# Adding the experts' rows into the residual by accumulating gathers

### Which function is being tuned?

```
# t: normalised tokens, gate: weight of each token's two experts, else 0
hid = silu(t @ w_gate[e]) * (t @ w_up[e])         # for each expert e
y   = sum over e of (hid[e] * gate[:, e]) @ w_down[e]
x   = x + g2 * y
out = x * rsqrt(mean(x * x) + 1e-6) * final_g
```

### What was edited?

The gathers write into `x` itself with an addition in the DMA, first one choice for all token tiles, then the other, each behind the first one's landing on the same tile. VectorE waits for both and adds only the PSUM bank, which now holds only the last expert's rows.

```
-FIRST = 3
...
         for c in range(TT):
-            if c < FIRST:
-                dve.wait_ge(fy_in[c], 32)
-                for k in range(2):
-                    link(v.tensor_tensor(x[:, c, :], x[:, c, :], fy[:, c, k, :], ALU.add))
+            dve.wait_ge(fy_in[c], 32)
             if c >= 1:
                 mean_square(c - 1)
...
         pool.wait_ge(S["moe_stored"], 1)
-        for c in range(TT):
-            for k in range(2):
-                g.indirect_dma_start(fy[:, c, k, :], None, t["yd"],
-                                     bass.IndirectOffsetOnAxis(ap=slot_u[:, k, c:c + 1], axis=0)).then_inc(fy_in[c], 16)
+        for k in range(2):
+            for c in range(TT):
+                if k:
+                    pool.wait_ge(fy_in[c], 16)
+                g.indirect_dma_start(x[:, c, :], None, t["yd"],
+                                     bass.IndirectOffsetOnAxis(ap=slot_u[:, k, c:c + 1], axis=0),
+                                     compute_op=ALU.add).then_inc(fy_in[c], 16)
...
         for c in range(TT):
-            if c >= FIRST:
-                pe.wait_ge(fy_in[c], 32)
-            if c >= 2:
-                pe.wait_ge(S["x2_ready"], max(2, 2 * c - 4))
+            if c >= 3:
+                pe.wait_ge(S["x2_ready"], 2 * c - 4)
             for hf in range(2):
                 cols = slice(512 * hf, 512 * hf + 512)
                 to = bank[(2, 6, 0)[c % 3] + hf]
-                for q in range(2) if c >= FIRST else ():
-                    mm(to[:, :], ident, fy[:, c, q, cols], start=q == 0, stop=False)
                 if c == 0:
                     pe.wait_ge(S["y_right" if hf else "y_left"], NE)
-                mm(to[:, :], picked[:, c * P:(c + 1) * P], ylast[:, cols], start=c < FIRST, stop=True).then_inc(S["sum_ready"], 1)
+                mm(to[:, :], picked[:, c * P:(c + 1) * P], ylast[:, cols], start=True, stop=True).then_inc(S["sum_ready"], 1)
```

### Where does the old version spend its time?

One profiled execution on the slowest core, in us unless ns is written; L12 is line 12 of the kernel. 1 busy time (PEld: TensorE's weight loads), 2 busy tenths in 40 slices (PEclk: granted clock), 3 DMA queues, 4 the chain that ended last, 5 costly groups with the idle time before them and its releaser, 6 DMA issues.

```text
span 696.6 us, 13799 instructions
## 1 busy us (share of the span) xinstructions
PE 653.4 (94%) x5898; PEld 441.1 (63%) x5898; DVE 261.2 (37%) x547; ACT 137.4 (20%) x314; POOL 160.1 (23%) x188
## 2 busy tenths in 40 slices
PE   3899999999999999999989999999999889999886
PEld 3557555646446776544579786967687658756742
DVE  5310099920034884332368512022112111212067
ACT  6112210111146674211231010000010001001013
POOL 6127950720014541031104200000000000001050
PEclk9999999999999999999999999999999999999998
DMA  9995860606967303093197998969999999999884
GB/s 321 391 331 78 253 242 1 242 0 255 319 228 308 122 2 123 0 360 153 58 366 254 344 389 296 390 239 368 388 391 355 388 379 372 391 392 407 357 284 171
DMA packets 51025, 186.52 MB, mean 268 GB/s; under 512 B 7537, under 2 KB 9994, under 8 KB 46609
## 3 DMA queue, kind: packets, MB, share of 16 engines
q1 hardware_dynamic: 43408, 163.18, 63.3%
q0 software_dynamic: 7440, 22.37, 10.2%
q10 hardware_dynamic: 112, 0.04, 0.0%
HBM read 163.33 MB, written 22.31 MB: 267 GB/s over the span
## 4 chain that ended last, share of the span: by engine, by line
PE 83%; DMA 10%; issue 2%; DVE 1%; ACT 1%; POOL 1%; SPq 0%; POOLq 0%; ACTq 0%; DVEq 0%
PE bank L1939 17%; PE bank L1638 12%; PE bank L1762 10%; PE bank L1966 5%; PE bank L1957 5%; PE bank L1701 5%; DMA slots<-in_w_ada 4%; PE bank L1643 4%; PE bank L1581 4%; DMA slots<-in_moe_w_down 3%; PE bank L1947 3%; PE bank L1599 3%; PE bank L1796 2%; DMA scratch_yd<-re 2%; PE bank L1920 2%
## 5 line engine op out<-in xcount | busy, mean ns | idle before, releaser
L1939 PE MATMUL bank<-rc,rb 128*64 128x108 f32 (+6 forms) x1536 | 91.4, 260 | 7.7 <-issue 5.0
L1939 PEld LDWEIGHTS bank<-rc,rb 128*64 128x64 f32 (+1 forms) x1536 | 89.8, 148 | 8.2 <-issue 4.8
L1638 PE MATMUL bank<-ra,slots 128*128 128x512 f32 x192 | 83.3, 594 | 0.4 <-DVE ra L938 0.4
L1762 PE MATMUL bank<-slots,rc 128*128 128x512 f32 x160 | 69.9, 593 | 0.0
L1638 PEld LDWEIGHTS bank<-ra,slots 128*128 128x128 f32 x192 | 36.2, 190 | 45.6 <-issue 44.6
L1522 POOL COPY gi<-ridx 128x1 uint32<-128x1 uint32 x16 | 3.9, 243 | 228.9 <-PE bank L1920 216.5
L953 DVE SCALAR_TENSOR_TENSOR re<-re,cwT 128x670 f32<-128x670 f32 x60 | 52.3, 944 | 0.0
L1762 PEld LDWEIGHTS bank<-slots,rc 128*128 128x128 f32 x160 | 29.9, 190 | 34.9 <-issue 34.9
L608 ACT ACTIVATE rb<-bank 128x512 f32<-128x512 f32 (+1 forms) x64 | 30.3, 524 | 109.5 <-PE bank L1638 49.7
L1405 POOL TENSOR_TENSOR mod<-mod,vecT 128x8 f32<-128x8 f32 (+1 forms) x8 | 19.6, 2452 | 127.3 <-ACT mod L608 127.2
L1278 DVE TENSOR_TENSOR re<-re,bank 128x256 f32<-128x256 f32 (+7 forms) x22 | 8.0, 367 | 103.4 <-PE bank L1939 103.4
(11 more groups left out here) (317 smaller groups left out, 889.5 us busy)
## 6 DMA issues: line engine op xcount, KB each, us to landing
slots<-in_w_ada SPq DMA_DIRECT2D x10, 2048.0 KB, 13.0
slots<-in_moe_w_gate SPq DMA_DIRECT2D x8, 2048.0 KB, 12.7
rb<-in_moe_w_gate SPq DMA_DIRECT2D x8, 2048.0 KB, 15.2
slots<-in_moe_w_up SPq DMA_DIRECT2D x8, 2048.0 KB, 16.1
slots<-in_moe_w_down SPq DMA_DIRECT2D x8, 2048.0 KB, 16.3
rb<-in_moe_w_up SPq DMA_DIRECT2D x8, 2048.0 KB, 15.1
rb<-in_moe_w_down SPq DMA_DIRECT2D x8, 2048.0 KB, 13.9
scratch_yd<-rb SPq DMA_DIRECT2D x1, 7680.0 KB, 21.2
```

The source lines that it names most:

```text
L1638: ins = mm(b[:, :], w[:, k, m * P:(m + 1) * P], hT[:, k, 0:NLAT], start=k == 0, stop=k == KD - 1)
L1762: ins = mm(b[:, :], mT[:, k, i * P:(i + 1) * P], wo[k // 4][:, k % 4, 512 * hf:512 * hf + 512], start=k == 4, stop=k == 3)
L1939: ins = mm(bank[q + h][a * m:a * m + m, f * n:f * n + n], w[:, k, o:o + m], rows[:, k, 0:n], start=k == 0, stop=k == KD - 1)
```

### How fast was the old version?

| what | value |
| --- | --- |
| median of 3 runs | 698.76 us (696.51 to 701.02) |
| span of the profiled execution | 696.6 us; its own time was not recorded apart from the three above |
| PE busy | 653.4 us, 94% |
| DVE / ACT / POOL busy | 261.2 / 137.4 / 160.1 us |
| chain that ended last | PE 83%, DMA 10%, issue 2% |
| software DMA queue | 7440 packets, 22.37 MB |

### What was predicted before the run?

It took the ten gathers, then TensorE's matmul chain, to bound the kernel's end. With accumulation, 663.9 + 4.4 + 10 x 2.64 = 694.7, plus 1.28 and 6.3, gave 702.3; it predicted 704 us, range 694 to 718.

### Faster or slower?

The edit hardly moved the run time (+0.43%).

The kernel after takes 701.36 us (median of 22 runs, 699.53 to 704.14) against 698.82 us (694.78 to 701.29) for the kernel before: a ratio of 1.0043, 95% interval 1.0028 to 1.0057, so 2.5 us or 0.4% slower. The prediction said 704 us, within 1% of before, with a range of 694 to 718.

The account below looks back on a forecast made before the run.

Parts of the forecast that it names:

- The price of an accumulating gather: Each final gather: a plain gather's 1.34 us plus 1.30 us to read its destination, one after the other, 2.64 us.
- The rival price: Final gathers: reading, adding, writing back as dependent steps, 4.3 us each; last lands at 711, kernel 721 us; over 1% slower 0.45.
- The start of the gathers: Before the ten final gathers' transfer time: 4.4 us of start, taken from eight plain gathers (15.1 us against 10.7 by rate).
- What ends last: Kernel end: last gather lands at 694.7, then 1.28 us of adds and 6.3 us to the end of the span.
- Free accumulation as an upper bound: Kernel end if accumulating costs nothing: tile 0 complete at 676.3, four 2.6 us rounds, adds and tail; 695, gain under 2 us.
- The size: Whole kernel: the end of the span comes at 702.3, or 5.7 us more than before.

### Why was the prediction right, and where a step missed?

**The main cause.** The kernel became slower because the ten accumulating gathers, with the order that they were given, cost its end more than the removed adds and matmuls were worth. A plain gather of 128 rows of 4 KB held the DMA engines for 1.48 us, an accumulating one for 2.76, so ten hold them for 27.6 us instead of 14.8, in a stretch where the engines were already nearly full (DMA share 0.92 to 1.04 from 666 to 680 in the kernel before). Three kernels with the same code for TensorE and VectorE show what this costs: plain gathers tile by tile, with the addition left out, took 690.93 us (7.0 less than the kernel before, at 697.96 beside it); plain gathers in the new order, first choices ahead of second ones, 695.03; accumulating ones in the new order 701.36, against 698.82 for the kernel before beside them. The removed work was worth 7.0 us. The order took back 4.1 and accumulating 5.5, with each kernel taken against the kernel before beside it (6.3 by the bare medians), which leaves the measured loss of 2.5 us. The split holds for this sequence of steps: with accumulating gathers, an order that completed tile 0 with the fourth gather gained nothing (702.56 us).

**The price of an accumulating gather** was forecast as two reads one after the other, 1.34 us for the gather and 1.30 for its destination, 2.64 us. It measured 2.76, and 1.28 more than a plain gather counted in the same way. The step held in its size. The second read was priced by a store, as a stand-in, so that it came this close does not show that the hold is two reads in a row. The Trainium skill, page "DMA: Bandwidth & Descriptors", section "Rules for kernel authors", says that an accumulate reads its destination and writes it later. The longer hold for the same counted 5.24 MB fits that; no counter here shows the extra read by itself. The rival price, 4.3 us a gather with reading, adding and writing back in turn, was worked out from no row; the 2.76 us rule it out.

**The start of the gathers** was mis-sized. The prediction added 4.4 us, from the end of the first issue, to ten gathers' time and put the last landing 31.7 us after the first issue (694.7 - 662.96). In the trace of the kernel after, the last gather packets fell between 691 and 692, about 30 us after the first issue at 661.67. The DMA share was 0.98 already from 664 to 666, right behind the end of the first issue at 663.26. So most of the 4.4 us was no empty start: data was moving in it, and the ten gathers counted that data again.

**What ends last** was named incompletely. The prediction let the end follow from the last landing. The chain shows VectorE instead: tile 0 complete at 682.03, then rounds of 2.65 us with no gather to wait for, the last tile's adds starting at 692.65, and 6.3 us from their end to the end of the span (693.93 to 700.2). The prediction had this wall (a moment before which the end cannot come) in hand, but worked it out only for the case of free accumulation. With its own 2.64 us, counted from the end of the first issue at 663.9, it would have given 663.9 + 4.4 + 6 x 2.64 + 4 x 2.6 = 694.5 for the start of the last tile's adds, beside 694.7 for the last landing: two walls at nearly the same place. The trace has them about 1 us apart (last packets between 691 and 692, the adds at 692.65). Interleaving the accumulating gathers shows what the second wall does: VectorE began 5 us earlier after the first gather, yet the last landing came at 694.70, 31.7 us after the first gather (the first tiles' stores held the engines for 2.5 us in that stretch), and the kernel took 702.56 us, no less.

**Free accumulation as an upper bound** was said to end at 695, a gain of under 2 us. Its own terms (tile 0 complete at 676.3, four rounds of 2.6, 1.28 of adds and 6.3) make 694.3, a gain of 2.3. Plain gathers in the same order, the addition left out, gained 2.9 us (695.03 against 697.96). There tile 0 was complete 12.5 us after the first issue, where the prediction had 13.3 (676.3 - 662.96): the same start term, too long.

**The size.** From the first final gather's issue to the end of the span, the profiled execution grew by 4.9 us (33.6 to 38.5), close to the 5.7 forecast; the medians moved by only 2.5. That the 4.9 came so close is in part luck: the last landing was put about 1.7 us too late, and VectorE's rounds, which the sum left out, brought the last adds about 1 us behind the real one. In the profiled pair the first gather came 1.3 us earlier after the change, though the program up to there is the same. Whether that is scatter or something the change does to the stretch before is not settled by one profile each.

### What carries over to other kernels?

Before an addition moves from a compute engine into a DMA, look at the DMA share of the stretch where it will run: here the engines were already nearly full, so work taken off VectorE and TensorE came back as DMA time. Count a longer hold of the engines for an accumulating gather (here 1.9 times a plain one: 2.76 against 1.48 us). Work out each moment before which the end cannot come: first piece complete plus the consumer's rounds, and last landing plus what follows it. Where the two lay about 1 us apart, as here, bringing only the first forward returned nothing. When two accumulations into one buffer must follow each other, an order that hides the wait can also delay the first finished piece: with plain gathers this order cost 4.1 us.

### What did the runs show of the hardware?

- GpSimd needed longer to issue an accumulating gather: 1.54 us against 0.94, so one every 1.84 us against 1.24. With half the bytes in each row it still took 1.54. It stayed below the 2.76 us for which the engines hold a full gather, and the DMA share was 0.98 or more from 664 on, so behind the first gather the issue did not set the pace.
- The waits of GpSimd for the first choice's landing (0.44, 0.93 and 0.94 us) did not set it either: the DMA share was 1.04 to 1.11 from 674 to 682.
- TensorE stood idle from 673.6 to 683.4 in the kernel after; its granted clock fell to 0.66 from 678 to 680 and to 0.50, the 1.2 GHz level, from 680 to 688. Its last eight matmul records took 6.41 us together where the twelve before them had taken 5.57. VectorE never waited for them: the idle time before its adds ended with a gather or with ScalarE.
